# Earlier row maxima and a different transfer order between projection and attention, in a two-layer encoder step

## The edit

The early pieces start one unit earlier, three behind each item, and all 20 are placed by the first item of the last unit; DVE takes them in three lots, at steps 8, 9 and 10. The transfer of the first component's row maxima is issued by ACT between the second and third items of the last unit, ahead of the stores of step 10 and 11. In SP's queue, the reloads of adaLN weights are spread over units 14 to 20 in place of eleven at unit 14, those of a unit stand ahead of the stack loads of that unit, and the value loads move two units back. Two adaLN blocks move from the middle of DVE's steps to the last two.

```diff
-P_FEW = 48
+P_FEW = 45
@@
-EARLY_UNIT = [(FOX_Q0 + 4 + y // 3, y % 3) for y, n in enumerate([4, 3, 3, 3, 3, 99]) for _ in range(n)][:len(EARLY_RING)]
+EARLY_UNIT = [(FOX_Q0 + 3 + y // 3, y % 3) for y, n in enumerate([3, 3, 3, 3, 3, 3, 99]) for _ in range(n)][:len(EARLY_RING)]
@@
-ADA_PROJ = [1, 1, 1, 1, 1, 1, 2, 2, 2, 2, 1, 0]
-ADA_MID = 9
+ADA_PROJ = [1, 1, 1, 1, 1, 1, 2, 2, 2, 2, 2, 1]
+ADA_MID = 7
@@
-ADA_AFTER = {11: range(8, 10), 12: (10,), 13: (11,), 14: range(12, 23), 15: (23, 24), 18: (25,), 19: (26,)}
+ADA_AFTER = {11: range(8, 10), 12: (10,), 13: (11,), 14: range(12, 16), 15: (16, 17), 16: (18, 19), 17: (20, 21), 18: (22, 23), 19: (24,), 20: (25, 26)}
@@ def first_loads(li):
                 for u in range(2):
                     stack_load(li, u)
-                sp.wait_ge(v_out[0], (li + 1) * 128)
-                value_load_(li, 0)
@@ (SP, the loop over units)
-                    if li == 0 and u == PROJ_BASE + 5:
+                    if li == 0 and u == PROJ_BASE + 6:
...
-                    if u == FOX_Q0 + 3:
-                        first_loads(li)
                     if li == 0:
                         for n in ADA_AFTER.get(u - PROJ_BASE, ()):
                             sp.wait_ge(ada_done, 2 * n + 2)
                             back_load(n + ADA_SLOTS)
+                    if u == FOX_Q0 + 3:
+                        first_loads(li)
+                    elif u == FOX_Q0 + 5:
+                        value_load_(li, 0)
@@ (PE, bank_free)
-                        pe.wait_ge(p_kept, item[0] - (5 if y < P_FEW + 3 else 2))
+                        pe.wait_ge(p_kept, item[0] - (5 if y < P_FEW else 2))
@@ (ACT, project)
                             if n > first and g == 1:
                                 finish(n - 1)
+                            if n == 11 and g == 1:
+                                row_load(li, 0)
...
-                row_load(li, 0)
                 finish(11)
                 store(11)
@@ (DVE, project)
-                    if n in (9, 10):
-                        for q in EARLY_RING[0:4] if n == 9 else EARLY_RING[4:]:
+                    if n in (8, 9, 10):
+                        for q in EARLY_RING[:6] if n == 8 else EARLY_RING[6:15] if n == 9 else EARLY_RING[15:]:
                             ring(li, q, *RING[q][2:])
```

## The computation

```python
for li in range(2):
    mod = silu(c) @ w_ada + b_ada                    # adaLN: shift, scale, gate, two each
    h = rmsnorm(x) * (1 + sc1) + sh1
    rq, rk, rv, rg, fq, fk, fv, ff, dq, dk, dv = split(h @ w_in)
    r = silu(rg) * group_norm(retention(rope(rq), rope(rk), rv))
    f = attention(fq, fk, fv, decay=cumsum(log_sigmoid(ff + b)))   # 6 heads of 64, per-frame causal
    d = a1 - lam * a2, head_rmsnorm                  # 6 heads, two softmaxes of 32 each, chunk causal
    x = x + g1 * (concat([r, f, d]) @ w_out)
    h = rmsnorm(x) * (1 + sc2) + sh2
    x = x + g2 * (relu(h @ w_up) ** 2 @ w_down)
y = rmsnorm(x)
```

## Baseline

| | |
|---|---|
| time, median of 3 runs | 3512.62 us (3512.17 to 3523.88) |
| the profiled execution, its own time | 3517.43 us |
| its span | 3515.7 us, mean granted TensorE clock 0.974 |
| PE busy | 3313.3 us (94%) |
| DVE busy | 1737.5 us (49%) |
| ACT busy | 950.8 us (27%) |
| POOL busy | 876.4 us (25%) |
| chain that ended last | PE 81%, DVE 8%, ACT's queue 4%, DMA 3% |

### Profiler output for the unedited kernel

How to read it: one execution, slowest core, us unless ns; L and a number is a source line. 1 busy time by engine, 2 the same in 40 slices (tenths; PEclk the granted TensorE clock), 3 DMA queues, 4 the chain that set the end, 5 groups by cost and what they waited for, 6 DMA issues and landing times.

```text
span 3515.7 us, 50019 instructions
## 1 busy us (share of the span) xinstructions
PE 3313.3 (94%) x19286; PEld 2968.1 (84%) x19286; DVE 1737.5 (49%) x3073; ACT 950.8 (27%) x1698; POOL 876.4 (25%) x478
## 2 busy tenths in 40 slices
PE   6999988799989999999989999989999899999998
PEld 3977887566779999999988788876677899999997
DVE  4735246565467555555582452236544833333335
ACT  3131111475342111111131311136634411111112
POOL 1311213121212232222322123222222222222321
PEclk8999999899999999999999999999999999999999
DMA  5511558633211222222222113672340111111112
GB/s 202 175 34 56 183 175 265 186 67 82 65 49 61 85 78 84 78 78 77 78 66 68 33 55 124 180 223 60 72 92 20 47 37 48 42 46 44 42 48 68
DMA packets 135684, 313.64 MB, mean 89 GB/s; under 512 B 52716, under 2 KB 73524, under 8 KB 132448
## 3 DMA queue, kind: packets, MB, share of 16 engines
q1 hardware_dynamic: 90848, 224.38, 21.7%
q10 hardware_dynamic: 44672, 87.03, 7.6%
HBM read 240.24 MB, written 57.90 MB: 85 GB/s over the span
## 4 chain that ended last, share of the span: by engine, by line
PE 81%; DVE 8%; ACTq 4%; DMA 3%; ACT 2%; issue 1%; SPq 1%; DVEq 0%; POOL 0%; POOLq 0%
PE ps L1325 20%; PE ps L1300 18%; PE ps L1241 9%; PE ps L973 6%; PE ps L1028 4%; PE ps L1218 3%; PE ps L1111 3%; PE ps L1154 3%; PE ps L1174 3%; PE ps L955 2%; PE ps L997 1%; DVE tn L1968 1%; DMA crossed<-straight 1%; DVE h_lo L1981 1%; DVE act_lo L2336 1%
## 5 line engine op out<-in xcount | busy, mean ns | idle before, releaser
L736 POOL CAST w_hi<-raw 128x1024 fp32r<-128x1024 f32 x212 | 230.8, 1089 | 2141.5 <-PEq L1331 500.9
L2149 DVE SCALAR_TENSOR_TENSOR x<-ps,mod,x 128x352 f32<-128x352 f32 (+2 forms) x768 | 354.5, 488 | 449.8 <-PE ps L1325 357.4
L739 POOL TENSOR_TENSOR w_lo<-raw,w_hi 128x1024 fp32r<-128x1024 f32 x212 | 527.8, 2490 | 36.7 <-POOL w_hi L736 36.7
L1325 PE MATMUL ps<-act_hi,w_hi 128*128 128x352 f32 x1536 | 501.8, 327 | 10.1 <-DVE act_lo L2336 10.1
L1325 PE MATMUL ps<-act_lo,w_hi 128*128 128x352 f32 x1536 | 498.6, 325 | 0.0
L1325 PE MATMUL ps<-act_hi,w_lo 128*128 128x352 f32 x1536 | 496.1, 323 | 0.0
L1300 PE MATMUL ps<-h_hi,w_hi 128*128 128x352 f32 x1344 | 434.8, 323 | 10.1 <-DVE x L2149 7.7
L1300 PE MATMUL ps<-h_lo,w_hi 128*128 128x352 f32 x1344 | 431.0, 321 | 0.0
L1300 PE MATMUL ps<-h_hi,w_lo 128*128 128x352 f32 x1344 | 431.0, 321 | 0.0
L1791 ACT ACTIVATE relu_b<-ps,consts 128x352 f32<-128x352 f32 x192 | 106.5, 555 | 1143.5 <-PE ps L1300 1124.2
L1241 PE MATMUL ps<-pT,vb 128*128 128x512 f32 (+5 forms) x1080 | 399.6, 460 | 8.5 <-ACT pT L1705 8.5
(11 more groups left out here) (220 smaller groups left out, 6084.5 us busy)
## 6 DMA issues: line engine op xcount, KB each, us to landing
raw<-in_w SPq DMA_DIRECT2D x212, 512.0 KB, 3.7
ada_next<-in_w_ada SPq DMA_DIRECT2D x48, 512.0 KB, 4.3
ada_w<-in_w_ada SPq DMA_DIRECT2D x24, 512.0 KB, 5.8
kb<-scr_k SPq DMA_DIRECT2D x36, 328.0 KB
kb<-scr_k SPq DMA_DIRECT2D x60, 164.0 KB
qb<-scr_q SPq DMA_DIRECT2D x36, 264.0 KB
ada_nat<-in_w_ada_first SPq DMA_DIRECT2D x8, 1024.0 KB, 20.6
qb<-scr_q SPq DMA_DIRECT2D x60, 132.0 KB
```

The source lines that it names most:

```text
L736: pool.tensor_copy(hi, raw[:, uc % 2, 0:width]).then_inc(pool_hi, 1)
L739: pool.tensor_tensor(lo, raw[:, uc % 2, 0:width], hi.bitcast(F32), ALU.subtract).then_inc(w_ready, 1)
L1325: last = mm(ps[:, i % 6, 0:GW], w[:, k * 256 + o * 128:k * 256 + o * 128 + 128], (act_lo if low else act_hi)[:, k * T + g * GW:k * T + (g ...
L2149: last = v.scalar_tensor_tensor(xs, ps[:, bank, a - g * GW:b - g * GW], gs, xs, ALU.mult, ALU.add)
```

## Timing with the edit

New time over old: 0.9984, so close to no change.

The changed kernel takes 3509.05 us (median of 12 runs, 3501.88 to 3515.26) and the kernel before 3512.93 us (median of 12, 3509.86 to 3523.88). The ratio, taken over all runs, is 0.9984, 95% interval 0.9976 to 0.9992: faster by 0.16%, which is 5.6 us (the medians lie 3.9 us apart), where 24 us were forecast and some 10 us was the least that the range allowed.

The account below looks back on a forecast made before the run. The prediction took PE's waits at the projection-attention seam as the bound: 7 + 7 + 9 + 2 - 3 - 1 = 21 us, about 3 more from the clock, so 24 us and 3488.5 us, between 3474 and 3503.

Parts of the forecast that it names:

- nothing else bounds the kernel there: Seam between projection and attention: PE stands still, waiting 11.1 us in layer 0 and 10.5 in layer 1 for first maxima.
- 7 + 9 + 2 less 3 less 1: Layer 0's seam: gains from first maxima, split weights and DVE reductions, less charges for late pieces or adaLN blocks and later maxima.
- 7 for the maxima: Layer 0's seam: issuing the first row maxima's transfer earlier saves 7 us of the 11.1 us wait.
- 2 for DVE's lots: Layer 0's seam: DVE reductions no longer coming in one lot at the end save 2 us.
- 9 less 3: Layer 0's seam: earlier raw weights gain 9 of 11.1 us; late stacks and the last adaLN blocks cost 3.
- The 1 us charged for later maxima: After the seam: the 6.5 us wait for the second component's maxima stays or grows by 1 or 2; 1 us charged.
- the two late adaLN blocks: Layer 0, end of DVE's steps: two blocks of 2.5 us each, within a 3 us charge shared with possibly late stacks.
- Layer 1's 7 us: Layer 1's seam: the first maxima's transfer, issued earlier, saves about 7 us of the 10.5; some 3 to 4 stay.
- The 3 us for the clock: Whole kernel: a clock that falls less when PE idles less gives about 3 us more.
- The strongest rival: Layer 0, unit 31: late stacks stall PE and delay SP's loads, returning 20 us; about 3517 us, no separate chance given.

## Review

### Why the prediction was wrong

**The main cause.** The prediction counted only what the change does at the seam between projection and attention and took nothing for the move of one burst of loads (the broadcast conditioning rows and five blocks of adaLN weights) from behind unit 21 to behind unit 22, though the diff has it. That move alone, put into the kernel before, made it 9.6 us slower (3524.22 against 3514.63 us, ratio 1.0028, interval 1.0017 to 1.0039). Taken out of the changed kernel, it made that one faster: 3494.62 us, ratio to the kernel before 0.9946 (0.9932 to 0.9959) where the changed kernel has 0.9984. The chain of waits shows how. The burst, 3.6 MB, is issued at 405 to 410 us in place of 362 to 365, just ahead of ACT's first rotary exchange (eight small transfers between two SBUF buffers, which DVE's rotation of queries and keys needs); the exchange lands 11.1 us after its last issue in place of 4.0; and the first half of layer 0's projection runs at the pace of the exchanges, so PE waits for ACT's evictions 21.2 us from 430 to 540 us in place of 12.6, and starts its later products 8.8 us late. The next largest miss is the seam of layer 1, which gained 0.5 us in the traces where 7 were forecast.

**The failed step** is the sentence that PE's seam is the only place where something else bounds the kernel ("nothing else bounds the kernel there"), taken for the whole reach of the diff. The kernel before already had PE busy only 87.3 us of 410 to 510, with its clock at 0.93: that stretch was bound by exchanges, and a delay of one of them there was paid for in full. The prediction rests on no row of it.

**Layer 0's seam was forecast at 7 + 9 + 2 less 3 less 1, so 14 us, and came out at 13.9, by luck.** With only the half of the change that is about the row maxima put into the kernel before (SP's queue and the adaLN blocks untouched) the kernel took 3502.1 us, ratio 0.9967 (0.9956 to 0.9978), and the seam gained 10.7 us, where the prediction had 7 for the maxima and 2 for DVE's lots. SP's order and the adaLN blocks, forecast at 9 less 3, added 6.5 with the burst in its old place and 3.2 with it moved, though the wait for split weights (11.1 us) did fall to nothing. The 1 us charged for later maxima (the third component's, whose stack is in `qb`; the prediction took them for the second's) was not needed: that wait was 6.5 us and is 6.6. A part went to the two late adaLN blocks, which the prediction priced at 5 us. In the chain of the changed kernel they stand for 7.7 us ahead of DVE's last high-low split (start, us):

```profile
613.15 1.24 DVE ada_out L1881 x2
...
620.82 0.08 DVE ada_out L1881
620.89 1.45 DVE lo L2267
```

PE waits 9.2 us for the exponential behind it, against 6.2 in layer 1, which has no such blocks. With ACT's first exponentials moved out of the way PE waited 7.9 us for DVE's first reductions, which also stand behind these blocks, against 0.9 in layer 1. That the blocks alone make that difference was not tried.

**Layer 1's 7 us were mis-sized.** Of the 10.5 us for the first maxima the prediction let 3 to 4 stand, and none is left: the transfer is issued at 2319.3 us, before the last item ends, and the first scores start at 2323.5, behind the last eviction. But a wait of 6.2 us came in behind them: ACT's program has the last high part, the last stores and the end of the phase ahead of its first exponential. The chain of the changed kernel shows it (start, us):

```profile
2323.03 0.37 ACT out L1609
2323.44 0.45 ACTq L1636
...
2324.01 1.31 ACT hi L1625
2325.34 2.86 DVE lo L2267
2328.22 0.34 ACTq L1633
2328.59 0.46 ACTq L1635
2329.08 0.82 ACTq L1636
...
2330.27 0.70 ACT pT L1706
```

The exponential starts 7.2 us after the start of the last eviction. So the first component can give 10.5 less 6.2, or 4.3 us, and the trace gains 4.2 up to its first products. Of these, 3.7 are lost again at the next two components, so that the seam of layer 1 gains 0.5: the second component's maxima are waited for 0.7 us, which they weren't before, the third's 2.2 us in place of 1.0, and the mean clock from 2360 to 2390 us is 0.94 in place of 1.00. With the first two exponentials moved ahead of those stores in the changed kernel the wait fell to 1.1 us, nothing was given back, and the kernel took 3499.22 us, ratio 0.9954 (0.9937 to 0.9971). How much of the 3.7 us belongs to the change is open, as the same code varies there: in the kernel before with the burst alone moved, whose layer 1 is unchanged, the products of this seam took 4.7 us longer. So the change's own gain there lies between nothing and some 5 us.

**The 3 us for the clock** can't be told apart in the time. The granted clock rose from 0.83 to 0.89 in 560 to 640 us, as foreseen, but fell from 0.93 to 0.90 in 410 to 510. With the burst back in place it was 0.94 and 0.93 in these two stretches, and 0.978 over the span, against 0.976 for the changed kernel and 0.974 before.

**The strongest rival**, stacks landing after the first early piece is due, did not come about: the stacks were issued from 547 us on, and the longest wait of PE ahead of an early piece is one of 2.8 us for DVE's reductions. Without the moved burst the sum was near, 3494.62 us, 20 us below the kernel before, against 24 forecast; but that too is in part luck, as its trace gains 17.2 us at layer 0's seam where 14 were forecast, and 0.2 at layer 1's where 7 were.

### What to carry to other kernels

A diff has to be priced line by line, also where a line only moves a load by one step: ask for each moved transfer what else is in flight at the new time, and whether the work that needs those others is on the chain. Here PE was busy 87% of a stretch and waited for small transfers between SBUF buffers; a prefetch of 3.6 MB from another queue, moved in front of them, added 9.6 us. And when a wait for data is taken away, read the program order of the next engine that must act: here ACT's last stores stood where the maxima had been.

### What the runs showed of the hardware

- Eight exchange transfers of 66 KB issued by ACT landed 4.0 to 4.2 us after the last issue in the three kernels with 199 to 226 GB/s moving over 404 to 432 us, and 11.1 to 12.2 us with 344 to 346 GB/s in the three that have SP's 3.6 MB just ahead.
- Issuing became slow too. One store of 16 KB held ACT's queue for 5.17 us in the changed kernel, right behind SP's burst:

```profile
408.27 5.17 ACTq L1656 DMA_DIRECT2D out_v_s<-v_st  x1
```

  against 1.77 us before (4.49 to 5.17 us in the three kernels with the burst there, 1.36 to 1.80 in the others):

```profile
411.18 1.77 ACTq L1656 DMA_DIRECT2D out_v_s<-v_st  x1
```

- In one pair of traces a slightly longer short wait went with a larger loss. In layer 1 the wait for the third component's maxima was 1.0 us in the kernel before and 1.9 in the kernel with the burst alone moved, whose code there is the same. In the first the clock stayed at its full level (2.4 GHz) afterwards, in the second it was at 1.2 GHz for a part of the stretch. The stretch 2370 to 2400 us, before:

```profile
2370.00:2400.00 30.00, 28.95 (x124) 18.64 (x122) 18.10 (x43) 20.03 (x38) 4.83 (x2) 1.00 0.31 75
```

  and with the burst moved:

```profile
2370.00:2400.00 30.00, 28.09 (x106) 17.94 (x105) 15.17 (x37) 17.83 (x33) 4.84 (x2) 0.89 0.33 74
```

  Over the products of this seam the second kernel took 4.7 us longer. Of these 3.9 arise at this wait and in the 8 us behind it, and 0.9 is the longer wait itself.
